# Eight more tokens gathered row by row, eight fewer in the dense expert products, and the routing tables stored by group of experts

**Profile.** How to read it: one execution, slowest core, us unless ns; L and a number is a source line. 1 busy time by engine, 2 the same in 40 slices (tenths; PEclk the granted TensorE clock), 3 DMA queues, 4 the chain that set the end, 5 groups by cost and what they waited for, 6 DMA issues and landing times.

```text
span 3801.5 us, 55133 instructions
## 1 busy us (share of the span) xinstructions
PE 3762.2 (99%) x20205; PEld 3452.8 (91%) x20205; DVE 2359.6 (62%) x4032; ACT 1263.2 (33%) x1639; POOL 1708.2 (45%) x1452
## 2 busy tenths in 40 slices
PE   8999999999999999999999999999999999999999
PEld 5778778888888887889999999999999999999999
DVE  5482453000000207886978888888888888888887
ACT  3433453333333323224642222222232222222222
POOL 1444334444444663444025555455544555654232
PEclk9999999999999999999999999999999999999999
DMA  6222112222222322224579899889888898889786
GB/s 208 89 89 100 67 67 88 99 99 90 98 99 99 134 99 104 106 105 153 218 281 340 322 339 332 316 320 331 327 290 296 318 338 312 319 315 335 278 292 216
DMA packets 187939, 800.91 MB, mean 211 GB/s; under 512 B 21024, under 2 KB 59944, under 8 KB 134440
## 3 DMA queue, kind: packets, MB, share of 16 engines
q1 hardware_dynamic: 100864, 492.61, 35.8%
q0 software_dynamic: 83840, 303.09, 22.3%
q10 hardware_dynamic: 3128, 3.88, 0.5%
HBM read 762.39 MB, written 37.09 MB: 210 GB/s over the span
## 4 chain that ended last, share of the span: by engine, by line
PE 94%; DMA 2%; DVE 2%; issue 1%; ACT 0%; POOL 0%; ACTq 0%; POOLq 0%; SPq 0%; DVEq 0%
PE bank L1816 94%; DMA grow<-v_rows,g_col 2%; DVE w_lo L1634 0%; DMA grow<-u_rows,g_col 0%; DVE g_acc L1669 0%; DMA tables<-wt 0%; PE bank L1985 0%; DVE xT L1688 0%; ACT w_hi L835 0%; POOL w_lo L766 0%; POOL grow L803 0%; DVE arena L1238 0%; PE bank L1992 0%; DVE arena L1247 0%; DVE smax L1364 0%
## 5 line engine op out<-in xcount | busy, mean ns | idle before, releaser
L675 POOL TENSOR_TENSOR p_lo<-ring,p_hi 128x512 fp32r<-128x512 f32 x432 | 563.5, 1305 | 669.3 <-ACT p_hi L835 669.3
L1816 PE MATMUL bank<-h_hi,w_hi 128*128 128x368 f32 (+1 forms) x2304 | 781.2, 339 | 10.2 <-DVE w_lo L1634 4.0
L1816 PE MATMUL bank<-h_lo,w_hi 128*128 128x368 f32 (+1 forms) x2304 | 775.4, 337 | 0.0
L1816 PE MATMUL bank<-h_hi,w_lo 128*128 128x368 f32 (+1 forms) x2304 | 775.2, 336 | 0.0
L1816 PE MATMUL bank<-act_hi,w_hi 128*128 128x368 f32 x2048 | 676.3, 330 | 0.5 <-DVE xT L1688 0.5
L1816 PE MATMUL bank<-act_hi,w_lo 128*128 128x368 f32 x2048 | 675.6, 330 | 0.0
L1816 PE MATMUL bank<-act_lo,w_hi 128*128 128x368 f32 x2048 | 671.1, 328 | 0.0
L835 ACT ACTIVATE w_hi<-ring 128x1024 fp32r<-128x1024 f32 (+1 forms) x351 | 408.6, 1168 | 680.4 <-PE bank L1816 653.5
L803 POOL DMA_INDIRECT grow<-v_rows,g_col x288 | 383.8, 1332 | 530.8 <-DVE g_acc L1669 358.3
L803 POOL DMA_INDIRECT grow<-u_rows,g_col x288 | 369.0, 1281 | 560.2 <-DVE grow L1662 243.8
L835 ACT ACTIVATE p_hi<-ring 128x512 fp32r<-128x512 f32 x464 | 292.7, 632 | 789.0 <-PE bank L1816 784.7
(11 more groups left out here) (224 smaller groups left out, 5410.0 us busy)
## 6 DMA issues: line engine op xcount, KB each, us to landing
ring<-w_exp SPq DMA_DIRECT2D x182, 1024.0 KB
ring_more<-w_exp SPq DMA_DIRECT2D x74, 1024.0 KB
ring<-w_mix SPq DMA_DIRECT2D x64, 1024.0 KB, 4.9
tables<-wt SPq DMA_DIRECT2D x12, 2048.0 KB, 6.5
wg<-tables SPq DMA_DIRECT2D x96, 256.0 KB
ring<-w_qk SPq DMA_DIRECT2D x20, 1024.0 KB, 4.9
ring<-w_o SPq DMA_DIRECT2D x16, 1024.0 KB, 4.9
ring<-w_pq SPq DMA_DIRECT2D x16, 1024.0 KB
```

The costliest lines, as they stand in the source:

```text
L675: nc.gpsimd.tensor_tensor(p_lo[:, part, :], ring[slot][:, part, :], p_hi[:, part, :].bitcast(F32), ALU.subtract).then_inc(quarter_lo, 1)
L1816: return nc.tensor.matmul(out, lhsT, rhs, start=start, stop=stop)
```

**Timings so far.**

| quantity | value |
|---|---|
| time, median of 3 runs | 3802.84 us (3798.93 to 3802.95) |
| profiled execution: time, span | 3803.27 us, 3801.5 us |
| granted TensorE clock, mean | 0.997 |
| busy: TensorE, VectorE, ScalarE, GpSimd | 99%, 62%, 33%, 45% |
| chain that ended last | PE 94%, DMA 2%, DVE 2%, issue 1% |
| transfers | 800.91 MB, mean 211 GB/s |
| matmuls 368 wide with `act` operands | 3 x 2048 |
| tables built (VectorE and TensorE) | about 1772 to 1956 us of the span |
| turns and tail | about 1993 to 3795 us of the span |

**Computes.**

```python
def peer(h, w_peer_q, peer_keys, peer_u, peer_v):      # h: 512 tokens x 2048
    q = (h @ w_peer_q).reshape(B, S, 8, 2, 128)
    s = jnp.einsum('bshcd,hckd->bshck', q, peer_keys)  # scores against 2 x 128 keys
    sv, si = lax.top_k(s, 16)
    cand = sv[..., 0, :, None] + sv[..., 1, None, :]
    cidx = si[..., 0, :, None] * 128 + si[..., 1, None, :]
    fv, fpos = lax.top_k(cand, 16)
    idx, g = cidx at fpos, softmax(fv)                 # 128 experts and weights for a token
    act = gelu(einsum('thkd,td->thk', peer_u[idx], h)) * g
    return einsum('thk,thkd->td', act, peer_v[idx])
```

**Modification.** It moves 8 tokens from the dense part to the gathered part: the dense width is 360, and the second gathered set is 24 tokens on 96 partitions, 4 ways, with 32 rows of `u` and 32 of `v`. Gathered rows in all: 2 x 160, before 2 x 144; the 64 of the second set are now 96 partitions high. While the tables are built, VectorE does one gathered row for each of the 12 blocks, and the subtraction that makes `w_lo` of a tile goes to GpSimd there. The tables lie in DRAM as 16 groups of experts, a partition's blocks side by side: a store writes 16 pieces of 1 KB for each partition, a load reads 3 KB pieces, in 4 transfers for a group and not 6. The rows of each tile come from one list. `ohB` has 2 buffers instead of 4, several small buffers have other places, and the table stores have no gather waiting for them.

```diff
-NX = 16
-NS = P // NX
+NX, NS = 24, 4
+XP = NX * NS
 TM = S - P
 ND = TM - NX
...
-ROWS_U = PAIRS + NX
-W_PIECES, G_PIECES = 6, 4
-MORE_DOT = (2, 5, 8, 10, 12, 14)
-MORE_ADD = (2, 5, 8, 10, 12, 14)
-FIRST_ROWS = (1, 2, 2, 1, 1)
+ROWS_U = PAIRS + XS
+W_PIECES, G_PIECES = 4, 4
+FIRST_ROWS = (1, 1, 1, 1, 1)
+N_TAB = NTB
+TURN_ROWS = (1, 1, 2, 1, 1, 2, 1, 1, 2, 1, 2, 2, 1, 2, 2, 1)
+MIDDLE_ROWS = (1, 1, 1, 2, 0, 1, 1, 1, 2, 1, 2, 2, 1, 2, 2, 1)
 LAST_ROWS = (1, 1, 2, 1, 1, 2, 1, 1, 2, 1, 2, 1, 0, 1, 0, 1)
+TAIL_ROWS = (1,) * 24 + (2, 1, 2, 1, 2, 1, 1, 0)
...
-        ohB = [place(f"ohB{i}", 180.5 + 4 * i, [HT, P]) for i in range(4)]
+        ohB = [place(f"ohB{i}", 179 + 4 * i, [HT, P]) for i in range(2)]
...
-        table_dram = nc.dram_tensor("tables", [NTB, P, NKEYS * TB], F32).ap()
+        table_dram = nc.dram_tensor("tables", [NG, P, NTB * JG * TB], F32).ap()
...
 # GpSimd
+            for r in range(N_TAB):
+                pool.wait_ge(gath_col, r + 1)
+                for half in range(2):
+                    if r:
+                        pool.wait_ge(gath_free, 2 * r + half - 1)
+                    pool.sem_inc(pool_held, 1)
+                    pool.indirect_dma_start(grow[half][:, :], None, half_rows[0],
+                                            bass.IndirectOffsetOnAxis(g_col[r % 4][:, half:half + 1], 0)).then_inc(gath_in[half], 16)
+                column(g_both, r + 2, (r + 2) % 4)
+                low(R_TAB + 1 + r, (R_TAB + 1 + r) % 2)
...
 # VectorE, behind the third of a table block's four parts
-                        low((b + 1) % 2, 2 * t + b + R_TAB + 2)
+                        table_row(2 * t + b)
```

More of the change, by code:

```diff
@@ L57 @@
 PAIRS = PH * TOPK
+XS = PAIRS // NS
 EPS = 1e-6
@@ L85 @@
 R_V = R_TAB + 2 * JG
-R_DVE = R_TAB + 1
+R_DVE = R_TAB + NTB + 1
 TOK_AFTER, X_AFTER, EXP_AFTER, ROUTE_AFTER = 4, 5, 5, 6
@@ L89 @@
 HALF_USED = 3 * (T_PQ - T_LRU)
-ROWS_U = PAIRS + NX
-W_PIECES, G_PIECES = 6, 4
-TAIL_MORE = ((), (), (), ())
-TAIL_LESS = ((4, 6), (4, 6), (5,), (7,))
-MORE_DOT = (2, 5, 8, 10, 12, 14)
-MORE_ADD = (2, 5, 8, 10, 12, 14)
-FIRST_ROWS = (1, 2, 2, 1, 1)
-N_FIRST = sum(FIRST_ROWS)
-N_DOT, N_ADD = 2 * JG + len(MORE_DOT), 2 * JG + len(MORE_ADD)
-N_LOOP = 3
+ROWS_U = PAIRS + XS
+W_PIECES, G_PIECES = 4, 4
+FIRST_ROWS = (1, 1, 1, 1, 1)
+N_TAB = NTB
+N_FIRST = N_TAB + sum(FIRST_ROWS)
+G_TURN = 6
+T_LAST = 2 * JG * G_TURN + 4
 X_TURNS = 8
-G_TURN, T_LAST, N_TURN = 6, 4, 12
+TURN_ROWS = (1, 1, 2, 1, 1, 2, 1, 1, 2, 1, 2, 2, 1, 2, 2, 1)
+MIDDLE_ROWS = (1, 1, 1, 2, 0, 1, 1, 1, 2, 1, 2, 2, 1, 2, 2, 1)
 LAST_ROWS = (1, 1, 2, 1, 1, 2, 1, 1, 2, 1, 2, 1, 0, 1, 0, 1)
-N_LAST = sum(LAST_ROWS)
+TAIL_ROWS = (1,) * 24 + (2, 1, 2, 1, 2, 1, 1, 0)
+ROWS_AT = [N_FIRST]
+for n in (*TURN_ROWS * G_TURN, *MIDDLE_ROWS, *TURN_ROWS * (NG - LAG - G_TURN - 2), *LAST_ROWS, *TAIL_ROWS):
+    ROWS_AT.append(ROWS_AT[-1] + n)
+assert ROWS_AT[T_LAST] == ROWS_U and ROWS_AT[-1] == 2 * ROWS_U
 R_TAIL = R_V + 2 * JG * (NG - LAG)
@@ L224, in hybrid_block @@
         ohA = [place("ohA", 112, [KC, S])[:, HT * i:HT * i + HT, TM:] for i in range(2)]
-        ohB = [place(f"ohB{i}", 180.5 + 4 * i, [HT, P]) for i in range(4)]
-        wt = [place(f"wt{i}", (144, 164.5)[i], [NKEYS, TB]) for i in range(2)]
+        ohB = [place(f"ohB{i}", 179 + 4 * i, [HT, P]) for i in range(2)]
+        wt = [place(f"wt{i}", 144 + 16 * i, [NKEYS, TB]) for i in range(2)]
         act_hi = [place("act_hi", 155.5, [JG, ND], F32R)[:, :, :], place("act_hi2", 32, [KC, S], F32R)[:, 0:JG, 0:TM]]
@@ L232, in hybrid_block @@
         g_more = ones[:, :]
-        g_twice = place("g_twice", 202, [PAIRS])
+        g_twice = place("g_twice", 189, [PAIRS])
         g_both = spare[:, 0:2 * PAIRS].bitcast(U32).rearrange("p (a b) -> p a b", b=2)
         half_rows = [w.rearrange("r (a n) -> (r a) n", a=2) for w in (u_rows, v_rows)]
-        gel = [place(f"gel{i}", 196.5 + 1.5 * i, [ND]) for i in range(2)]
-        rst = [place(f"rst{i}", 199.5 + 0.375 * i, [3, TB]) for i in range(2)]
+        gel = [place(f"gel{i}", 199.5 + ND / 256 * i, [ND]) for i in range(2)]
+        rst = [place(f"rst{i}", 176 + 0.375 * i, [3, TB]) for i in range(2)]
         g_w = spare[:, 2 * PAIRS:]
@@ L243, in hybrid_block @@
         x_h = place("x_h", 144, [D])
[L244 to L249, removed]
+        x_of = place("x_of", 188, [PAIRS])
+        x_wof = place("x_wof", 188.5, [PAIRS])
+        x_idx = place("x_idx", 203.75, [XS])
+        x_both = iota[:, 0:2 * XS].bitcast(U32).rearrange("p (a b) -> p a b", b=2)
+        x_w = vecs[:, 0:XS]
+        x_dot = iota[:, 2 * XS:3 * XS]
         x_act = x_dot
-        x_more = vecs[:, NX:2 * NX]
-        x_sel = vecs[:, 2 * NX:3 * NX]
+        x_more = iota[:, 3 * XS:]
+        x_sel = bgate[:, 0:NX]
         ident_r = place("ident_r", 203, [P], F32R)
@@ L322, in hybrid_block @@
         grec = at(MV + 64, TT * PH)
-        routeT = at(XL, 3, TM)
+        routeT = place("routeT", 195, [3, TM])
         bank = [ctx.enter_context(nc.psum_tensor(f"bank{i}", [P, S], F32)) for i in range(8)]
@@ L550, in store_table @@
                 sync.wait_ge(tab_copied, min(8 * block + 8, TAB_PARTS))
-                sync.dma_start(table_dram[bass.ds(block, 1)].rearrange("a p n -> p (a n)"),
-                               wt[b][:, :, :].rearrange("p a b -> p (a b)")).then_inc(tab_out[b], 16)
+                part = slice(JG * TB * block, JG * TB * (block + 1))
+                sync.dma_start(table_dram[:, :, part].rearrange("g p n -> p g n"),
+                               wt[b][:, :, :].rearrange("p (g j) b -> p g (j b)", g=NG)).then_inc(tab_out[b], 16)
             def table_block(t, b, first):
@@ L568, in load_weights @@
                     of = slice(blocks * p, blocks * (p + 1))
-                    sync.dma_start(wg[a][:, of, :], table_dram[of, :, bass.ds(JG * TB * g, JG * TB)].rearrange("t p n -> p t n")
+                    part = slice(JG * TB * blocks * p, JG * TB * blocks * (p + 1))
+                    sync.dma_start(wg[a][:, of, :], table_dram[bass.ds(g, 1), :, part].rearrange("a p (t n) -> p (a t) n", t=blocks)
                                    ).then_inc(wg_in[a], 16)
@@ L587, in _ @@
                 load_expert(n + 3, (n + 1) % 2)
-                at = 2 * (n - R_TAB - NTB - 1)
-                load_weights(LAG, 0, (at, at + 1))
+                at = n - R_TAB - NTB - 1
+                load_weights(LAG, 0, range(W_PIECES * at // 3, W_PIECES * (at + 1) // 3))
             store_gelu(JG * LAG - 1, 1)
@@ L776, in _ @@
             low(3, 1)
-            with pool.Fori(2, R_DVE // 2) as t:
+            with pool.Fori(2, R_TAB // 2) as t:
                 for b in range(2):
                     low(2 * t + b, b)
-            low(R_DVE - 1, (R_DVE - 1) % 2)
+            low(R_TAB, R_TAB % 2)
             pool.wait_ge(x_ready, 2)
             for k in range(NS):
-                part, of = slice(NX * k, NX * k + NX), slice(NX * k, NX * k + NX)
+                part, of = slice(NX * k, NX * k + NX), slice(XS * k, XS * k + XS)
                 pool.dma_start(x_idx[part, :], x_of[P - NX:, of]).then_inc(x_put, 16)
@@ L789, in column @@
             def column(index, i, b):
-                nc.gpsimd.tensor_copy(g_col[b][:, :], index[:, bass.ds(i, 1), :].rearrange("p a h -> p (a h)")).then_inc(gath_col, 1)
+                n = XP if index is x_both else P
+                nc.gpsimd.tensor_copy(g_col[b][0:n, :], index[0:n, bass.ds(i, 1), :].rearrange("p a h -> p (a h)")).then_inc(gath_col, 1)
             def gather(first, rows, index, t, following=None):
+                n = XP if index is x_both else P
                 for b in range(4):
@@ L798, in gather @@
                         to = 2 * (b % 2) + half
-                        if first == 0 and isinstance(t, int) and t == 0 and b == 1 and half == 1:
-                            pool.wait_ge(tab_out[1], 16 * (NTB // 2))
                         pool.wait_ge(gath_free, 8 * t + 2 * b + half + 1 + 2 * first)
                         pool.sem_inc(pool_held, 1)
-                        pool.indirect_dma_start(grow[to][:, :], None, rows,
-                                                bass.IndirectOffsetOnAxis(g_col[b][:, half:half + 1], 0)).then_inc(gath_in[to], 16)
+                        pool.indirect_dma_start(grow[to][0:n, :], None, rows,
+                                                bass.IndirectOffsetOnAxis(g_col[b][0:n, half:half + 1], 0)).then_inc(gath_in[to], 16)
                     if following is None or b < 2:
@@ L816, in _ @@
                 column(g_both, b, b)
-            gather(0, half_rows[0], g_both, 0)
-            with pool.Fori(1, X_TURNS) as t:
+            pool.wait_ge(x_put, 32 * NS)
+            for r in range(N_TAB):
[8 more added lines that the diff above has]
+                low(R_TAB + 1 + r, (R_TAB + 1 + r) % 2)
+            with pool.Fori(N_TAB // 4, X_TURNS) as t:
                 gather(0, half_rows[0], g_both, t)
@@ L826, in _ @@
```

(109 more changed lines are left out.)

**After the run.** The kernel now needs 1.4% more time.

The changed kernel is slower: 3853.49 us (median of 4, 3842.73 to 3864.06) beside 3801.02 us, a ratio of 1.0138 with a 95% interval of 1.0103 to 1.0173. Its own runs spread over 21 us, those of the kernel before over 4 us. The profiled execution took 3860.67 us with a span of 3858.9 us.

A forecast was written before the change was run, and what follows sets the result against it. It took TensorE to bound the kernel where the change acts: 3803 - 41 (narrower matmuls) - 2 (fewer one-hot parts) + 4 (table blocks) - 4 (behind the tables) + 10 (new stalls) = 3770 us, between 3752 and 3801.

The forecast's parts named there:

- 12 blocks may lose some 4 us: Table blocks: VectorE, without idle time, swaps a 2.29 us subtraction for two 1.22 us dot products; about 4 us lost.
- 10 us of new stalls: Turns: with 23 gathered rows for 22, buffers must come round in 10.9 us, before 11.6; TensorE stalls 10 us more.
- 61.3 us that I read as waits for landings: Gathers before the change: VectorE already idles 67.5 us and 61.3 us for landings, a sign that the gather is tight.
- 0.417 ns a column: Dense matmuls: slope between 512 and 368 columns gives 162.9 ns at 360; 12288 matmuls save about 41 us.
- The 4 us that I expected behind the tables: Behind the tables, where a 9.38 us store stands in the chain: about 4 us won, offsetting the table blocks' loss.
- The other side that I wrote down: Turns: gathers can't come round faster, ten 23-row turns take 134 us, adding 86 us to 3760: about 3846; slower: 0.10.

**Why the prediction was wrong.**

I forecast 3770 us, faster, and the kernel took 3853 us. The change has one gain and two losses. With both losses taken away at once (table blocks as before the change, half the bytes in each later gather), the kernel took 3763.2 us, 39 us below the 3802.4 us of the kernel before, timed beside it. With the halved gathers alone it took 3813.0 us. So what was changed in the table blocks costs 3813.0 - 3763.2 = 50 us, and the transfers of the turns cost 3853.5 - 3813.0 = 40.5 us: 90 us against a gain of 39. (Some 4 us, in the 40.5 and in the 39 alike, are stalls of late turns that the kernel before had too.) The start of the turns bears the 50 us out: 2041.9 us in the changed kernel, 1992.0 us with both losses gone.

**The main cause: the subtraction that makes `w_lo`, moved to GpSimd, holds VectorE once in each table block.** I had taken the table stage as a swap of VectorE's durations, a subtraction of 2.29 us for two products of 1.22 us, and put 4 us on it (12 times the difference is 1.8 us). VectorE's list of work did get no longer than that. But while GpSimd's subtraction runs (4.6 to 5.8 us), a one-hot of VectorE that comes up takes 4.60 us, not 0.34, and ends within 0.1 us of the subtraction's end. VectorE had no idle time in this stage, so each 4.3 us went through to TensorE: a block grew from 15.2 to 19.6 us, some 48 us in 11 blocks. With the subtraction back on VectorE, no one-hot took over 0.58 us. With the gathered rows gone and the subtraction still on GpSimd, the longest took 4.63 us, as in the changed kernel. Of a block's 4.4 us more, the hold is 4.3, the gathered row 2.3, and the subtraction that left VectorE gives 2.2 back. The times show the table blocks' 50 us only as a whole: with the subtraction alone put back the kernel took 3849.9 us, 3.6 us less and within its spread, for VectorE had the subtraction again, and half of the 19 us won by the start of the turns was lost behind it. The failed step is "12 blocks may lose some 4 us": I counted what each engine has to do, and not whether the two can do it at once.

This is what the Trainium skill states (SBUF — State Buffer, section "Who interferes with whom"): VectorE and GpSimd share a pair of ports; whichever of a two-port VectorE instruction and a GpSimd instruction starts first holds it for its whole length, and "the other **fully blocks**". It names `tensor_scalar` among those that can be two-port, and counts in those with two inputs from SBUF if GpSimd reads SBUF. The trace agrees with both, at 4.60 us for the one-hots and at 3.88 us for the product that began inside a subtraction. It agrees in the other direction too: `ohA`, which began 0.07 us before the subtraction, kept its 1.22 us, and the subtraction then took 5.6 us, where one took 4.6 us in the profile before. Whether the one-hots ran in a two-port mode no run shows. Whoever had read the move by this rule would have had a hold of up to 4.3 us for a block ahead of time, from those 4.6 us less the one-hot's own 0.34.

**The transfers of the turns: the mechanism was named, the size was not.** I saw that a gathered row must come round faster (10.9 us, before 11.6) and put 10 us of new stalls on it; the transfers cost 40.5 us. (Of the 61.3 us that I read as waits for landings, 58.0 were.) With the gathers' bytes halved, and the same number of transfers and of products on VectorE, every turn took 126.2 us and the median landing of a `u` row was 4.4 us, where it had been 6.8 us. In the changed kernel turns took 126 to 144 us, and of the 38 us above 126.2 in its profiled execution 26 lie in the two turns that hold the `u` rows of the second token set. There are three parts in it. First, the kernel before was already at the edge: with nothing but the width changed to 360, its late turns took 128 to 132 us, and it gained 20 us, not 29. Second, a turn holds a row more. Third, the second token set's transfers are 96 partitions high, and the forecast gave that no price. They are slower than 128-high ones: filled up to 128 partitions, the median landing fell from 8.7 to 6.6 us in that stretch, and TensorE did 1534 matmuls in 260 us for 1428. The kernel then took 3839.4 us, 14 us less, but the runs of both spread widely, so that this third part is known from the trace better than from the time. The first two I can't divide, and whether it is the engines' share (0.92 busy from 2600 to 2860 us, 0.65 with halved gathers) or the length of a landing that binds stays open, since halving the bytes moves both.

The Trainium skill (SBUF — State Buffer, section "Door 1: The DMA port swizzle") has partitions 0 to 63 on 8 of the 16 ports that transfers use, and 64 to 127 on the other 8. By that a 96-high transfer puts two thirds of its rows on one half of the ports and, as an estimate from that map, would be no faster than a 128-high one. The trace agrees that it is no faster, and goes further: its landing took 8.7 us where the 128-high one took 6.6 us. Why it is slower is not shown.

**The narrower product was mis-sized.** I took 0.417 ns a column from the step between 512 and 368 columns, and so 3.3 ns for 8 columns and 41 us for 12288 matmuls. A matmul went from 166.7 to 164.3 ns, 0.3 ns a column, and 29 us. The line through two widths did not hold for the next 8 columns. The 4 us that I expected behind the tables did come once both losses were away: there TensorE waited 0.6 us for `w_lo`, before 4.3 us.

**In the turns, the clock adds to the stalls.** I had priced stalls by their length alone. In the changed kernel TensorE waited 6.9 us up to 2787.6 us; from 2785 to 2791 us its granted clock was 0.50, that is 1.2 GHz and not 2.4, and the first matmuls behind the wait came 0.30 us apart instead of 0.16. From 2600 to 2860 us its 1428 matmuls would fill 234.6 us at 164.3 ns each, and it was busy for 240.9: by this estimate the low clock took 6 us there, beside 19 us of idling. In the table blocks the grant fell as well (0.94 from 1800 to 1940 us, 1.00 with both losses gone), behind waits of up to 2.6 us for one-hots, but there VectorE was busy for 139.76 of 140 us and set the pace, so that no loss can be put down to the clock.

The other side that I wrote down, 3846 us, was near in time and half right in cause: it blamed the gathers for all of it, and they are 40 of 90 us. It had ten turns at 134 us; in the profile two came to 133 and 134 us, one to 144, and the others to between 126 and 128.

**What to carry to other kernels.**

Before work moves from VectorE to GpSimd, look whether VectorE is busy in that stage, and set GpSimd's duration, as a hold for each time that it is called, against what VectorE saves: here a hold of 4.3 us for 2.2 us saved. A product made narrower gains only as far as the transfers beside it follow; where they are 0.9 busy and the consumer already waits for landings, test the narrower width alone first. And a transfer over 96 partitions is to be priced from a trace, not by its bytes.

**What the runs showed of the hardware that was not expected.**

- One VectorE instruction of 0.34 us took 4.60 us beside a GpSimd subtraction of 5.6 us, and VectorE looks 100% busy meanwhile (139.76 of 140 us): the hold is inside the busy time, and only the duration of single instructions shows it.
- Indirect transfers of 96 x 4 KB: 267 ns for 4 KB moved by their queue, and 182 ns when they were 128 x 4 KB; the weight loads beside them landed in 10.4 us and 7.0 us.
- A 360-wide matmul in this stream takes 164.3 ns, a 368-wide one 166.7 ns, a 512-wide one 226.2 ns.
- With the gathers' bytes halved, the runs spread by 3 us in 3813; at full size by 21 us in 3853. Turns near the limit of the transfers are what made the time uncertain.
